# Second half of the first expert pair's up weights in two places outside the weight ring

### What does this kernel compute?

```python
def expert_choice_ffn(h, w_router, w_gate, w_up, w_down):
    B, T, D = h.shape
    cap = EC_CAPACITY_FACTOR * T // N_EXPERTS
    aff = jax.nn.softmax((h @ w_router).astype(jnp.float32), axis=-1)
    gate_vals, idx = lax.top_k(jnp.swapaxes(aff, 1, 2), cap)
    bidx = jnp.arange(B)[:, None, None]
    xs = h[bidx, idx]
    hid = jax.nn.silu(jnp.einsum('becd,edf->becf', xs, w_gate)) * jnp.einsum('becd,edf->becf', xs, w_up)
    out = jnp.einsum('becf,efd->becd', hid, w_down) * gate_vals[..., None].astype(h.dtype)
    return jnp.zeros_like(h).at[bidx, idx].add(out)
# in the layer, for the prompt and for the sample:
    h = rmsnorm(x, norm_ffn[l]) * (1.0 + sc2) + sh2
    x = x + g2 * expert_choice_ffn(h, ...)
```

### What does the change do?

The first pair's `("u", 1, 0)` goes to `reg_a` (the first four tiles of the residual, already stored to DRAM) in one load, `("u", 1, 1)` in four loads of 512 KiB to unused pieces of `hT_p`, `reg_b`, `reg_d` and `reg_c`. Both are issued between the first and the second up load of the pair, once the projection, the stores of the sample's residual and the gather of the sample's rows are done; they no longer wait for slots of the gate weights. The pair's remaining ten loads go through the ring, so its down weights take the slots after the second up load, and the later pairs begin at slot 5 instead of slot 1. The first pair leaves the loops of the sync, scalar and vector engines. Three semaphores are merged into one to make room for the two new ones.

```diff
-FIRST_SLOT = 1
+SPARE = {("u", 1, e): SLOTS for e in range(2)}
+HEAD_SLOT = dict(SPARE)
+HEAD_TURN = {what: 0 for what in SPARE}
+HEAD_USES = [0] * SLOTS
+for _n, _what in enumerate(what for what in PAIR_LOADS if what not in SPARE):
+    _slot = (1 + _n) % SLOTS
+    HEAD_SLOT[_what], HEAD_TURN[_what] = _slot, TURNS[_slot] + HEAD_USES[_slot]
+    HEAD_USES[_slot] += 1
+FIRST_SLOT = (1 + len(PAIR_LOADS) - len(SPARE)) % SLOTS
...
+        spare = [[reg_a[:, k4 * D:(k4 + 1) * D] for k4 in range(4)],
+                 [hT_p[:, :, :].rearrange("p k t -> p (k t)"), reg_b[:, 4 * D:5 * D], reg_d[:, 3 * D:4 * D], reg_c[:, 2 * D:3 * D]]]
...
-        acc_store = sem("residual_stored")
+        acc_store = [sem("sample_residual_stored"), sem("prompt_residual_stored")]
...
-        def chunk(m, kh, e):
-
+        def chunk(m, kh, e, head=False):
+
+            if head:
+                return HEAD_SLOT[(m, kh, e)], HEAD_TURN[(m, kh, e)]
             n = PAIR_LOADS.index((m, kh, e))
             s = (FIRST_SLOT + n) % SLOTS
-            return s, TURNS[s] + n // SLOTS
+            return s, TURNS[s] + HEAD_USES[s] - 2 + n // SLOTS
+
+        def uses(i, m, kh, e, head):
+
+            s, turn = chunk(m, kh, e, head)
+            return freed[s], (2 if s == SLOTS else turn + 1) if head else i * 2 + turn + 1
+
+        def weights(m, kh, e, k4, head):
+
+            s, _ = chunk(m, kh, e, head)
+            return wide[:, s, k4, :] if s < SLOTS else spare[e][k4]
...
-            with sp_eng.Fori(0, PAIRS) as i:
+            def expert_rows(i, m, kh, e):
+                wsrc = {"g": w_gate, "u": w_up, "d": w_down}[m][0]
+                src = wsrc[bass.ds(i * 2 + e, 1), kh * 512:(kh + 1) * 512, :]
+                return src.rearrange("o (p k) n -> p (o k) n", p=P)
+
+            def head_load(m, kh, e):
+                s, turn = chunk(m, kh, e, True)
+                sp_eng.wait_ge(freed[s], turn)
+                sp_eng.dma_start(wide[:, s], expert_rows(0, m, kh, e)).then_inc(loaded[s], 16)
+
+            for kh in range(2):
+                for e in range(2):
+                    head_load("g", kh, e)
+            head_load("u", 0, 0)
+            sp_eng.wait_ge(y_ps, 2 * NT)
+            sp_eng.wait_ge(pool_step, NT + 2)
+            sp_eng.wait_ge(ss2, NT - 1)
+            sp_eng.wait_ge(acc_store[0], 16 * (NT - 1))
+            sp_eng.wait_ge(g_s, 16)
+            sp_eng.dma_start(reg_a[:, 0:4 * D].rearrange("p (k n) -> p k n", k=4), expert_rows(0, "u", 1, 0)).then_inc(loaded[SLOTS], 16)
+            for k4 in range(4):
+                if k4 == 3:
+                    sp_eng.wait_ge(acc_done, 2 * NT)
+                sp_eng.dma_start(spare[1][k4].unsqueeze(1), expert_rows(0, "u", 1, 1)[:, k4:k4 + 1, :]).then_inc(loaded[SLOTS], 16)
+            head_load("u", 0, 1)
+            for kh in range(2):
+                for e in range(2):
+                    head_load("d", kh, e)
+            with sp_eng.Fori(1, PAIRS) as i:
                 for m, kh, e in PAIR_LOADS:
                     s, turn = chunk(m, kh, e)
                     sp_eng.wait_ge(freed[s], i * 2 + turn)
-                    wsrc = {"g": w_gate, "u": w_up, "d": w_down}[m][0]
-                    src = wsrc[bass.ds(i * 2 + e, 1), kh * 512:(kh + 1) * 512, :]
-                    sp_eng.dma_start(wide[:, s], src.rearrange("o (p k) n -> p (o k) n", p=P)).then_inc(loaded[s], 16)
+                    sp_eng.dma_start(wide[:, s], expert_rows(i, m, kh, e)).then_inc(loaded[s], 16)
...
                 def use(m, kh):
                     for e in range(2):
-                        s, turn = chunk(m, kh, e)
-                        pe.wait_ge(loaded[s], i * 32 + loaded_by(s, turn))
+                        s, turn = chunk(m, kh, e, head)
+                        if s == SLOTS:
+                            pe.wait_ge(loaded[s], 16 * 5)
+                        else:
+                            pe.wait_ge(loaded[s], loaded_by(s, turn) if head else i * 32 + loaded_by(s, turn))
...
-                            w = wide[:, chunk(m, kh, q * SW // CS)[0], k4, cols]
+                            w = weights(m, kh, q * SW // CS, k4, head)[:, cols]
...
-            with act.Fori(0, PAIRS - 1) as i:
+            hidden(0, True)
+            next_rows(1)
+            with act.Fori(1, PAIRS - 1) as i:
```

More of the change, by code:

```diff
@@ L294, in program @@
         s_x = [sem(f"x_loaded{i}") for i in range(NT)]
-        s_zero, pads_zero = sem("gate_weights_zeroed"), sem("conv_padding_zeroed")
-        loaded = [sem(f"ring_loaded{s}") for s in range(SLOTS)]
-        freed = [sem(f"ring_freed{s}") for s in range(SLOTS)]
+        s_zero, zeroed = sem("gate_weights_zeroed"), sem("zeroed_by_vector")
+        Z_ADA, Z_CONV, Z_SCORES, Z_ROWS = 1, 2, 3, 4
+        loaded = [sem(f"ring_loaded{s}") for s in range(SLOTS)] + [sem("spare_loaded")]
+        freed = [sem(f"ring_freed{s}") for s in range(SLOTS)] + [sem("spare_used")]
         pe_cols, pv_done = sem("param_columns"), sem("param_columns_copied")
         cs_done = sem("cond_silu")
-        ada_zero, adr_ps, adr_done = sem("mod_sums_zeroed"), sem("mod_rows_in_psum"), sem("mod_rows_copied")
+        adr_ps, adr_done = sem("mod_rows_in_psum"), sem("mod_rows_copied")
         ada_ps, ada_add, mods_done = sem("mods_turned"), sem("mods_added"), sem("mods_done")
@@ L321, in program @@
         vt_ps, vt_done, kt_ps, kt_done = sem("v_turned"), sem("v_tok"), sem("k_turned"), sem("k_tok")
-        sc_ps, sc_done, sc_zero = sem("scores_ps"), sem("scores_masked"), sem("scores_zeroed")
+        sc_ps, sc_done = sem("scores_ps"), sem("scores_masked")
         u_ps, s_done, s0_in = sem("updates_ps"), sem("states_done"), [sem("s0_loaded0"), sem("s0_loaded1")]
@@ L336, in program @@
         wrs_done, rb_ps, rb_done = sem("router_scaled"), sem("router_bias_sums"), sem("router_bias")
-        topk_s, topk_p, pads_done = sem("sample_topk_done"), sem("prompt_topk_done"), sem("row_pads_done")
+        topk_s, topk_p = sem("sample_topk_done"), sem("prompt_topk_done")
         slots_ps, rows_s_done, rows_p_done = sem("slots_ps"), sem("sample_slots_done"), sem("prompt_slots_done")
         nf_in = sem("norm_final_loaded")
-        acc_store = sem("residual_stored")
+        acc_store = [sem("sample_residual_stored"), sem("prompt_residual_stored")]
         g_s, g_p = sem("sample_rows_gathered"), sem("prompt_rows_gathered")
@@ L536, in _ @@
             pool.sem_inc(out_free, 1)
-            pool.wait_ge(acc_store, 16 * NT)
+            pool.wait_ge(acc_store[0], 16 * (NT - 1))
+            pool.wait_ge(acc_store[1], 16)
             for i in range(PAIRS - 1):
@@ L614, in ada_sum @@
                 if at == 0:
-                    pe.wait_ge(ada_zero, 1)
+                    pe.wait_ge(zeroed, Z_ADA)
                     pe.wait_ge(cs_done, 2)
@@ L1067, in sample_sums @@
                             rows = slice(q * SW, (q + 1) * SW)
-                            w = wide[:, chunk(m, kh, q * SW // CS)[0], k4, cols]
+                            w = weights(m, kh, q * SW // CS, k4, head)[:, cols]
                             r = mm(dst[rows, cols], xT[:, k, rows], w, k == 0, k == KT - 1)
                             if (m, kh, half, k4) == ("u", 1, 1, 3) and q % 2 == 1:
-                                r.then_inc(freed[chunk(m, kh, q // 2)[0]], 1)
+                                r.then_inc(freed[chunk(m, kh, q // 2, head)[0]], 1)
                     return r
@@ L1078, in prompt_sums @@
                             half, e = q // 2, q % 2
-                            s, _ = chunk(m, kh, e)
-                            w = wide[:, s, k4, half * 512:half * 512 + 512]
+                            s, _ = chunk(m, kh, e, head)
+                            w = weights(m, kh, e, k4, head)[:, half * 512:half * 512 + 512]
                             r = mm(dst[32 * q:32 * q + CP, :], xT(k, e), w, k == 0, k == KT - 1)
@@ L1255, in conv_input @@
                 if j == 0:
-                    act.wait_ge(pads_zero, 1)
+                    act.wait_ge(zeroed, Z_CONV)
                 if j >= 2:
@@ L1443, in _ @@
                 r.then_inc(ss2, 1)
-                act.dma_start(sum_rows[i * P:(i + 1) * P, :], acc[:, i, :]).then_inc(acc_store, 16)
+                act.dma_start(sum_rows[i * P:(i + 1) * P, :], acc[:, i, :]).then_inc(acc_store[int(i == NT - 1)], 16)
                 if i == NT - 2:
@@ L1463, in _, with hidden @@
                     A(gate_p, pa[0][:, 0:LT * P], ACT.Gelu_apprx_tanh).then_inc(empty[0], 1)
-            def hidden(i):
+            def hidden(i, head=False):
                 for half in range(2):
@@ L1469, in hidden @@
                     A(in_fours(hid_s[:, cols_]), fours(pa[0][:, cols_]), ACT.Silu).then_inc(silu_done, 1)
-                s, turn = chunk("g", 1, 1)
-                act.wait_ge(freed[s], i * 2 + turn + 1)
+                act.wait_ge(*uses(i, "g", 1, 1, head))
                 A(in_fours(hid_p), fours(p45[:, 0:512]), ACT.Silu).then_inc(silu_done, 1)
```

(28 more changed lines are left out.)

### What does the profiler show before the change?

One profiled execution on the slowest core, in us unless ns is written; L12 is line 12 of the kernel. 1 busy time (PEld: TensorE's weight loads), 2 busy tenths in 40 slices (PEclk: granted clock), 3 DMA queues, 4 the chain that ended last, 5 costly groups with the idle time before them and its releaser, 6 DMA issues.

```text
span 995.5 us, 18180 instructions
## 1 busy us (share of the span) xinstructions
PE 955.4 (96%) x7870; PEld 449.4 (45%) x7870; DVE 401.0 (40%) x881; ACT 320.7 (32%) x569; POOL 102.1 (10%) x112
## 2 busy tenths in 40 slices
PE   5999899999999999999899999999999999999996
PEld 4554456765666554463233333333333333333332
DVE  4476666564554663665041040410413204114115
ACT  5137746564553664333021030020300203002012
POOL 3200010000000011212101102011010110200100
PEclk9999999999999999999999999999999999999999
DMA  9990004404027631134999999999999999999982
GB/s 330 330 387 15 2 6 175 175 6 152 24 74 259 275 138 77 64 148 154 379 425 402 412 427 404 417 414 408 431 400 422 415 411 423 404 418 415 414 350 106
DMA packets 49395, 276.07 MB, mean 277 GB/s; under 512 B 4000, under 2 KB 12352, under 8 KB 37056
## 3 DMA queue, kind: packets, MB, share of 16 engines
q1 hardware_dynamic: 42000, 253.24, 62.8%
q0 software_dynamic: 5824, 16.81, 5.7%
q10 hardware_dynamic: 1520, 5.28, 1.4%
HBM read 262.30 MB, written 13.01 MB: 277 GB/s over the span
## 4 chain that ended last, share of the span: by engine, by line
PE 81%; DVE 7%; ACT 4%; DMA 3%; issue 3%; POOL 0%; SPq 0%; ACTq 0%; DVEq 0%; POOLq 0%
PE pa L573 54%; PE p L573 26%; DMA ring<-in_w_up_dram 2%; ACT reg_b L1198 1%; DMA ring<-in_w_ada_dram 1%; ACT reg_c L1198 1%; ACT L1198 1%; DVE reg_c L1634 1%; DVE reg_c L1679 1%; ACT reg_d L1198 0%; PE pa L1095 0%; DMA reg_c<-h_rows,row_s 0%; PE p L717 0%; PE p L724 0%; DVE reg_c L1676 0%
## 5 line engine op out<-in xcount | busy, mean ns | idle before, releaser
L573 PE MATMUL pa<-ring,reg_b 128*32 128x512 f32 (+1 forms) x3232 | 412.0, 593 | 3.9 <-ACT reg_b L1198 3.8
L573 PEld LDWEIGHTS pa<-ring,reg_b 128*32 128x32 f32 (+1 forms) x3232 | 147.1, 114 | 241.5 <-issue 241.2
L573 PE MATMUL pa<-reg_a,ring 128*128 128x512 f32 (+1 forms) x768 | 227.4, 450 | 5.9 <-DVE reg_a L1571 3.3
L573 PE MATMUL p<-ring,reg_b 128*16 128x512 f32 x1536 | 174.8, 597 | 2.8 <-DMA ring<-in_w_up_dram 2.7
L573 PEld LDWEIGHTS pa<-reg_a,ring 128*128 128x128 f32 x768 | 118.4, 191 | 98.6 <-issue 98.5
L1198 ACT ACTIVATE reg_b<-pa 128x512 f32<-128x512 f32 (+1 forms) x36 | 21.1, 609 | 341.7 <-PE pa L573 172.8
L573 PEld LDWEIGHTS p<-ring,reg_b 128*16 128x16 f32 x1536 | 54.5, 97 | 114.3 <-issue 113.4
L1989 DVE TENSOR_TENSOR reg_b<-reg_b,p 128x512 f32<-128x512 f32 x8 | 5.5, 688 | 237.0 <-PE p L573 237.0
L1198 ACT ACT_TABLE_LOAD x63 | 80.8, 1283 | 4.2 <-issue 2.9
L1975 DVE STREAM_TRANSPOSE reg_d<-reg_c 32x256 f32<-32x256 f32 x140 | 60.9, 435 | 1.8
L1198 ACT ACTIVATE reg_b<-reg_d,x_mod 128x128 f32<-128x128 f32 (+1 forms) x112 | 39.4, 439 | 52.5 <-DVE reg_d L1975 52.5
(11 more groups left out here) (303 smaller groups left out, 733.5 us busy)
## 6 DMA issues: line engine op xcount, KB each, us to landing
ring<-in_w_gate_dram SPq DMA_DIRECT2D x32, 2048.0 KB, 12.8
ring<-in_w_up_dram SPq DMA_DIRECT2D x32, 2048.0 KB, 12.0
ring<-in_w_down_dram SPq DMA_DIRECT2D x32, 2048.0 KB, 17.4
ring<-in_w_ada_dram SPq DMA_DIRECT2D x8, 2048.0 KB, 8.0
ring<-in_w_in_dram SPq DMA_DIRECT2D x6, 2048.0 KB, 19.7
ring<-in_w_ada_dram SPq DMA_DIRECT2D x8, 1024.0 KB, 12.5
ring<-in_w_out_dram SPq DMA_DIRECT2D x2, 2048.0 KB, 15.9
sum_rows<-reg_a ACTq DMA_DIRECT2D x5, 512.0 KB, 2.7
```

The source lines that it names most:

```text
L573: return nc.tensor.matmul(out, lhsT, rhs, start=start, stop=stop, **kw)
```

### How fast was the old version?

| | |
|---|---|
| time, median of 3 runs (lowest to highest) | 994.36 us (994.34 to 994.98) |
| the profiled execution: its own time, its span | 997.2 us, 995.5 us |
| mean granted clock of the matrix engine | 0.994 |
| busy: matrix engine, vector, scalar, GpSimd | 955.4, 401.0, 320.7, 102.1 us |
| chain that ended last: matrix engine, vector, scalar, DMA | 81%, 7%, 4%, 3% |
| moved by DMA | 276.07 MB, 277 GB/s over the span |

### What happened to the run time?

The edit hardly moved the run time (+0.34%).

| | before | after |
|---|---|---|
| time, median of 7 runs each, taken in turn | 994.72 us | 998.15 us |
| lowest to highest | 993.39 to 996.55 us | 996.65 to 999.75 us |
| ratio after to before, 95% interval | | 1.0034 [1.0022, 1.0046] |
| the profiled execution: its time, its span | 997.2, 995.5 us | 997.39, 995.6 us |

A forecast was written before the change was run, and what follows sets the result against it. The matrix engine was taken as the limit. From 994.36 us, removing the up-weight stop and its slow products took off 4.4 us and the late gather gave back 2.2 us: 992.2 us, range 989.8 to 994.9 us.

The forecast's parts named there:

- The matrix engine's one wait for weights: First expert pair: the matrix engine stops 2.68 us for the up weights' second half; removing this and slower products gains 4.4 us.
- the predicted ceiling of the gain: Removing the first pair's stop for up weights gains at most 4.4 us, to 990.0 us; other pairs gain nothing.
- Of this gain 1.7 us is the slow clock behind the stop: The 32 products behind the up-weight stop take 5.32 us instead of 3.62 us, at granted clock 0.79: 1.70 us.
- The spare loads meet the store and the gather of the prompt's rows: The early 4.2 MB fill the DMA engines for 9.6 us, covering the prompt rows' store (464.61) and gather (470.38).
- The gather lands some 2 us late: The prompt rows' gather, under streaming weights, lands some 2 us late and gives back about 2.2 us.
- near 475 us was the estimate: The early loads of the first pair's up weights were expected to end near 475 us.
- The slow clock after that stop: Slow clock after a wait for the prompt's rows: absent from the sum, 1.7 us in the way to lose.
- The last up load is just in time: The last up load, issued behind the prompt rows' gather, moves with it and should just be in time.
- The prediction's sentence on the way in which the change could lose: Store and gather queue 8 us, matrix engine waits 4.1 us or more, clock falls: 995.8 or 997 us; slower 0.11.

### Why was the prediction wrong?

It said 992.2 us, faster, with a range of 989.8 to 994.9 us and chances of 0.47 for faster by over 0.2%, 0.42 for within 0.2% and 0.11 for slower; the kernel took 998.15 us, 0.34% more than before.

The main cause: the 4 MiB of early weights (the spare loads) fill the DMA engines (share 0.95 instead of 0.31 over 10 us) just when the prompt's normed rows are stored to DRAM and gathered again, two small transfers, one behind the other, for which the matrix engine has next to no time to spare. The store took 8.7 us instead of 3.9 us, the gather 4.9 us instead of 3.0 us, and the matrix engine stopped for 4.78 us; then it ran on a slow clock (mean 0.66 over 10 us), which cost 2.83 us more. That is 7.6 us lost for 4.6 us gained. With the same loads issued behind the gather, and the rest of the change kept, the kernel took 995.48 us, as before the change (995.0 us).

The prediction's steps one by one:

- *The matrix engine's one wait for weights, 2.68 us in the first pair, is on the path, and the change removes it.* Right. It is gone from the trace after the change. With 3.5 of these 4 MiB left out, and nothing early, the kernel took 990.94 us, 4.1 us under before (ratio 0.9956 [0.9938, 0.9974]), so the predicted ceiling of the gain, a kernel time of 990.0 us, was about right; leaving the bytes out also frees the DMA engines, so it may be a little generous.
- *Of this gain 1.7 us is the slow clock behind the stop.* Right for the one execution in the profile, wrong as a rule. Three other executions with a stop of 2.5 to 2.75 us at the same place (a second one of the kernel before, and two variants that load these weights only once the prompt's rows are gathered) kept the full clock. In those, up and down weights were late for another 0.6 to 1.1 us further on, so part of the sum comes back in another form.
- *The spare loads meet the store and the gather of the prompt's rows.* Right, and it was the point on which all hung.
- *The gather lands some 2 us late, and this gives back 2.2 us.* This is the step that failed: the stop and the slow clock behind it cost 7.6 us in the trace. The gather by itself took 1.9 us longer (4.9 us instead of 3.0 us), near the 2 us of the forecast. What the sum put at nothing is the store ahead of it: it was named as covered by the stream but had no price. It took 4.8 us longer, and since the gather waits for the store, the two delays add up. With the earlier start of the stage in that execution (2.94 us) taken off, the gather was issued 3.75 us late and landed some 5.6 us late; the 0.8 us that the rows had lain ready in before (473.4 to 474.23) came off, so 4.8 us of stop. The stream also lasted longer than forecast: through near 475 us was the estimate, and the last spare load landed at 475.8 us, which is 478.7 us when the 2.94 us are added.
- *The slow clock after that stop.* The sum had none, though it charged 1.7 us of slow clock to the stop of 2.68 us; a slow clock there stood only in the sentence on how the change could lose. It cost 2.83 us. Stops of 3.04, 4.20 and 4.78 us for the prompt's rows, one execution each, were all followed by a slow clock.
- *The last up load is just in time.* Right: no wait for it shows after the change.

The prediction's sentence on the way in which the change could lose had the mechanism (store and gather both queue, the matrix engine waits 4.1 us, the clock falls) and gave 995.8 to 997 us, still under the 998.15 us measured, with a chance of 0.11 for slower. What it lacked was weight: the trace of before already showed gathers at 8.0 us under streaming weights, and in it the matrix engine used the gathered rows 3.9 us after the gather's issue.

That nothing else in the change costs time is shown: with the spare places, the turned ring and the first pair outside the loops kept, but each spare load held to the moment at which the slot of before came free, the kernel took 995.46 us, 1.0001 [0.9989, 1.0014] of before. Nor does one of the two small transfers alone bear the blame. With the spare loads held until the store had landed, the store took 4.5 us, but the gather 8.1 us, the stop was 4.20 us and the kernel took 998.35 us. With only half of the bytes early, the gather took 2.8 us, but the store 9.1 us, the stop was 3.04 us, and the gain was just used up (995.72 us).

Why issuing the loads behind the gather does not gain: from there on the DMA engines are full (shares of 0.94 and 1.03 between 474 and 494 us), and the weights arrive when the bytes ahead of them are through. The last piece landed at 495.9 us when it was issued at 475.42, and at 496.2 us when it was issued at 481.76; the stop for up weights was 2.70 and 2.75 us.

The Trainium skill, page "DMA: Bandwidth & Descriptors", section "Queues, rings and completion order", says that each DMA engine takes turns between the queues that have work for it, one packet at a time. By that rule a transfer on another queue need not wait for all of a stream. The trace agrees: after the change the store, issued at 461.67 us on GpSimd's queue, landed at 470.4 us, ahead of the four spare loads of 512 KiB (470.8 to 475.8 us), though the sync engine's queue had them all by 457.2 us. It did land 4.8 us later than in before, just behind the spare load of 2 MiB (469.2 us). With that load alone early it landed at 472.5 us, again just behind it (472.0 us). This fits the finding that half of the bytes delay the store as much as all; no run tests it by itself.

### What carries over to other kernels?

An idle stretch of the DMA engines is not free room if it is there because a chain of small transfers, each waiting for the one before, is on its way: a bulk load there can delay each link of the chain, and here the consumer's stop had a slow clock behind it in all three kernels with such a stop. Before moving a load, list the small transfers in its new stretch, take their landing times under load from elsewhere in the trace, add them along the chain, and compare the sum with the time that the consumer has to spare. And where the engines are full afterwards, issuing a load earlier gained next to nothing here (its landing came 0.3 us sooner for an issue 6.3 us sooner).

### What did the runs show of the hardware?

- The delay of a small store did not go with the bytes issued ahead of it: 512 KB took 3.9 us in before, 8.7 us with 4 MiB of weights issued ahead of it and not yet landed, and 9.1 us with 2 MiB. Both times it landed 0.5 to 1.2 us behind the 2 MiB load.
- A gather of 32 rows took 2.8 to 3.1 us where no early weights were left in flight, and 8.1 us when it was issued between 4 MiB of weights (3 MiB just ahead of it, 1 MiB just behind).
- A stop of 2.5 to 2.75 us of the matrix engine was followed by a lower granted clock in one of four executions (0.79 over 8 us), stops of 3.04 to 4.78 us in all three. What such a stop costs differs from execution to execution of the same kernel.
- Two profiled spans agreed within 0.1 us, while the kernels differ by 3.4 us: the granted clock of two early stretches (0.91 and 0.94 against 1.00) hid it. Comparing from a common point within the program brought it out.
